# State-space stage of a decoder trunk: Toeplitz rows as long runs in two buffers, products of three, a scan step of two operations, column groups

## The edit

- The Toeplitz tile has a new order of axes (token, pair, channel) with the chunk's tokens stored backwards, so that a row of responses goes to a partition as one run. It has two buffers, `toep_a` and `toep_b`, each filled once by SyncE alone; `toep_b` shares its memory with the tokens of the stage's beginning (`x4`, `h4`).
- ScalarE clears `toep_a`, `state_diag` and `toep_b` in the first part of the stage, and loads the table for GELU there; VectorE no longer clears.
- Complex products with the powers are formed by three products, not four, with the sums and differences of real and imaginary parts; the sum of C's two parts is made by TensorE.
- A scan step writes its products beside the chunk's input in `xin` and adds three values with one reduction.
- The outputs of a round lie in one bank, in four groups of 32 columns of the TensorE array (inside products) or two of 64 (carried products and turning). The last round is turned after the first part of the gated projection.
- GpSimd's first low parts of the weights wait for the states; weight tiles 2 and 3 are loaded after the second round's outputs and the others after the fourth's.

The diff, cut to its core:

```diff
@@ -162,49 +162,51 @@
...
-        toep = ss("toep", [P, 2, 2 * QP, P])
...
+        toep_a = ss("toep_a", [P, 2, CH, 2 * QP, C])
...
+        toep_b = ss("toep_b", [P, 2, CH, 2 * QP, C])
+        toep = (toep_a, toep_b)
+        tokens = toep_b[:, :, :, :, :].rearrange("p h t i c -> p (h t i c)")
+        x4 = tokens[:, 0:CH * D // 4].rearrange("p (s d) -> p s d", s=CH)
+        h4 = tokens[:, CH * D // 4:].rearrange("p (g s c) -> p g s c", g=C, s=CH)
...
-        xin = ss("xin", [P, 2, PAIRS, NCH])
...
+        xin = ss("xin", [P, 1 + NCH, 2, PAIRS])
+        state = bp[:, 0, :, :, :, :].rearrange("p r i s c -> p (r i s c)").rearrange(
+            "p (r i n) -> p r i n", r=2, i=PAIRS)
...
+        gain_raw = tmp_p[0:G, P:2 * P].rearrange("g (s c) -> g s c", s=CH)
+        y_out = tmp_p[:, :].rearrange("p (b t i) -> p b t i", b=2, t=CH)
...
+        RE, SUM, DIFF, IM = 0, 1, 2, 3
+        pw = ss("pw", [P, 4, KP, PAIRS])
+        c_sum = ss("c_sum", [P, PAIRS, C])
+        b_sum = ss("b_sum", [P, PAIRS, C])
...
@@ -441,12 +444,13 @@
...
-        def toeplitz_rows(eng, q, first):
-            for s in range(first, CH, 2):
+        def toeplitz_rows(eng, k):
+            for s in range(CH):
+                at = (CH - 1 - s) * C
                 for h in range(2):
-                    eng.dma_start(toep[s * C:(s + 1) * C, h, :, s * C:P],
-                                  kern[q // 2][h * C:(h + 1) * C, :, 0:P - s * C]).then_inc(toep_in, 16)
+                    eng.dma_start(toep[k][at:at + C, h, s:CH, :, :], kern[k][h * C:(h + 1) * C, 0:CH - s, :, :]
+                                  ).then_inc(toep_in[k], 16)
...
@@ -527,13 +531,16 @@
...
             sp.wait_ge(toep_zeroed, 1)
-            for q in range(0, ROUNDS, 2):
-                sp.wait_ge(kern_sb, 2 * (q + 2))
-                if q:
-                    sp.wait_ge(inside_done, q)
-                toeplitz_rows(sp, q, 0)
-            sp.wait_ge(yT_ps, ROUNDS)
-            for n in range(EARLY, FIRST_FFN):
+            sp.wait_ge(toep_b_zeroed, 1)
+            for k in range(2):
+                sp.wait_ge(kern_sb, 4 * (k + 1))
+                toeplitz_rows(sp, k)
+            sp.wait_ge(inside_done, 2)
+            sp.wait_ge(y_ps, 2)
+            for n in range(EARLY, 4):
+                load_static(n)
+            sp.wait_ge(y_ps, ROUNDS)
+            for n in range(4, FIRST_FFN):
                 load_static(n)
                 if n == FIRST_FFN - 1:
                     load_gain(norm_ffn_g[0:1, :])
@@ -668,25 +675,26 @@
...
+                step(pool.tensor_tensor(t, c_of(c_sum), p_of(RE), ALU.mult))
+                g = gk[:, q, 0, :, 1:KP, :]
+                step(pool.tensor_tensor(g, c_of(c_neg[:, 1, :, :]), p_of(SUM), ALU.mult))
+                step(pool.tensor_tensor(g, g, t, ALU.subtract))
...
-                step(pool.tensor_tensor(g, c_of(0), p_of(1), ALU.mult))
-                step(pool.tensor_tensor(t, c_of(1), p_of(0), ALU.mult))
-                step(pool.tensor_tensor(g, g, t, ALU.add))
-                g = gk[:, q, 0, :, 1:KP, :]
-                step(pool.tensor_tensor(g, c_of(0), p_of(0), ALU.mult))
-                step(pool.tensor_tensor(t, c_of(1), p_of(1), ALU.mult))
-                pool.tensor_tensor(g, t, g, ALU.subtract).then_inc(gk_im, 1)
+                step(pool.tensor_tensor(g, c_of(c_neg[:, 0, :, :]), p_of(DIFF), ALU.mult))
+                pool.tensor_tensor(g, g, t, ALU.add).then_inc(gk_im, 1)
...
             for p in range(PART_SLOTS):
-                if p == 2:
-                    pool.wait_ge(state_ready, 2)
-                    pool.wait_ge(toep_in, 16 * 2 * CH)
+                if p == 0:
+                    pool.wait_ge(state_bottom, ROUNDS)
+                    pool.wait_ge(toep_in[0], 16 * 2 * CH)
                 split_lo(pool, Before, p)
...
@@ -726,6 +734,13 @@
...
+            def clear(o, done):
+                activation(o, ones[:, 0:NCH].unsqueeze(1).to_broadcast([P, 4 * PAIRS, NCH]), ACT.Copy, scale=0.0
+                           ).then_inc(done, 1)
+            clear(toep_a[:, :, :, :, :].rearrange("p h t i c -> p (h t i c)").rearrange("p (a n) -> p a n", n=NCH),
+                  toep_zeroed)
...
@@ -748,17 +763,24 @@
...
+            act_e.wait_ge(pe_prep, 4)
+            activation(c_sum[:, :, :].rearrange("p i c -> p (i c)"), bank(3), ACT.Copy, scale=-1.0
+                       ).then_inc(c_sum_ready, 1)
+            clear(state_diag[:, :, :, :, :].rearrange("p r i h n -> p (r i h) n"), diag_zeroed)
...
+            act_e.wait_ge(bb_ready, 2)
+            activation(bb[:, 1, :, :].rearrange("p i c -> p (i c)"), bank(3), ACT.Copy).then_inc(bb_copied, 1)
+            act_e.wait_ge(bb_copied, 1)
...
@@ -766,19 +788,22 @@
...
+            act_e.wait_ge(u_ps, 4)
+            clear(tokens.rearrange("p (a n) -> p a n", n=NCH), toep_b_zeroed)
+            activation(small[:, 24:25], eps[:, :], ACT.Gelu_apprx_tanh)
...
                 act_e.wait_ge(xin_ps, q + 1)
-                activation(xin[:, :, q * QP:(q + 1) * QP, :], bank(6 + q % 2).rearrange("p (r i n) -> p r i n", r=2, i=QP),
-                           ACT.Copy).then_inc(xin_sb, 1)
+                activation(xin[:, 1:1 + NCH, :, q * QP:(q + 1) * QP].rearrange("p n r i -> p r i n"),
+                           bank(6 + q % 2).rearrange("p (r i n) -> p r i n", r=2, i=QP), ACT.Copy).then_inc(xin_sb, 1)
...
@@ -786,34 +811,24 @@
...
-            act_e.wait_ge(toep_zeroed, 1)
             for q in range(ROUNDS):
                 responses(q)
-                if q % 2:
-                    act_e.wait_ge(kern_sb, 2 * (q + 1))
-                    if q > 1:
-                        act_e.wait_ge(inside_done, q - 1)
-                    toeplitz_rows(act_e, q - 1, 1)
-            activation(state_diag[:, :, :, :, :].rearrange("p r i h n -> p (r i h) n"),
-                       ones[:, 0:NCH].unsqueeze(1).to_broadcast([P, 4 * PAIRS, NCH]), ACT.Copy, scale=0.0
-                       ).then_inc(diag_zeroed, 1)
-            act_e.wait_ge(diag_zeroed, 1)
-            activation(small[:, 24:25], eps[:, :], ACT.Gelu_apprx_tanh)
...
@@ -1102,7 +1117,6 @@
...
-            dve.memset(toep[:, :, :, :], 0.0).then_inc(toep_zeroed, 1)
...
@@ -1146,120 +1160,122 @@
...
+            tt(pw[:, SUM, 1:KP, :], pw[:, RE, 1:KP, :], pw[:, IM, 1:KP, :], add)
+            tt(pw[:, DIFF, 1:KP, :], pw[:, IM, 1:KP, :], pw[:, RE, 1:KP, :], sub).then_inc(pw_ready, 1)
...
-            tt(bb[:, 1, :, :], bb[:, 1, :, :], t, add).then_inc(bb_ready, 1)
...
+            dve.wait_ge(c_sum_ready, 1)
+            tt(b_im, bb[:, 1, :, :], t, add).then_inc(bb_ready, 1)
             dve.wait_ge(bb_ready, 1)
+            tt(b_sum[:, :, :], bb[:, 0, :, :], b_im, add).then_inc(bb_ready, 1)
...
+            dve.wait_ge(bb_copied, 1)
...
-                step(tt(o, b_of(0), p_of(r), mul))
-                step(tt(t, b_of(1), p_of(1 - r), mul))
-                done = bp_im if r else bp_re
-                tt(o, o, t, add if r else sub).then_inc(done, 1)
-                dve.wait_ge(done, q + 1)
...
+                step(tt(k, b_of(b_sum), p_of(RE), mul))
+                for r, done in ((0, bp_re), (1, bp_im)):
+                    if q >= 2:
+                        dve.wait_ge(bt_ps, 4 * (q - 2) + 2 * r + 2)
+                    o = bp[:, q % 2, r, :, 1:CH, :]
+                    step(tt(o, b_of(bb[:, 1 - r, :, :]), p_of(DIFF if r else SUM), mul))
+                    (tt(o, o, k, add) if r else tt(o, k, o, sub)).then_inc(done, 1)
+                    dve.wait_ge(done, q + 1)
...
-            p_out = bank(2).rearrange("p (r k i) -> p r k i", r=2, k=CH)
-            step(dve.tensor_copy(p_out, pw[:, :, 1:KP, :]))
...
+            step(tt(k, c_of(c_sum), p_of(RE), mul))
+            for r in range(2):
                 g = gk[:, q, r, :, 1:KP, :]
-                step(tt(g, c_of(0), p_of(r), mul))
-                step(tt(t, c_of(1), p_of(1 - r), mul))
-                (tt(g, g, t, add) if r else tt(g, t, g, sub)).then_inc(gk_last, 1)
-                dve.wait_ge(gk_last, 2 - r)
+                step(tt(g, c_of(c_neg[:, 1 - r, :, :]), p_of(DIFF if r else SUM), mul))
+                (tt(g, g, k, add) if r else tt(g, g, k, sub)).then_inc(gk_last, 1)
+                dve.wait_ge(gk_last, r + 1)
...
             for n in range(1, NCH - 1):
-                done = 3 * (n - 1)
+                done = 2 * (n - 1)
                 for k, lane in enumerate(lanes):
                     i = slice(k * HP, (k + 1) * HP)
                     if n > 1:
                         dve.wait_ge(lane, done)
-                    tt(prod[:, k, :, :, :], carry[:, :, :, i],
+                    tt(xin[:, n - 1:n + 1, :, i].rearrange("p z o i -> p o z i"), carry[:, :, :, i],
                        state[:, :, i, n].unsqueeze(1).to_broadcast([P, 2, 2, HP]), mul).then_inc(lane, 1)
                 for k, lane in enumerate(lanes):
+                    i = slice(k * HP, (k + 1) * HP)
```

(165 more changed lines are left out.)

85 lines of the change are left out of this document (27 added, 58 removed).

## The computation

```python
def per_sequence(ub):
    ug = ub.astype(f32).reshape(L, SSM_GROUPS, SSM_GROUP)
    x_re = jnp.einsum('lgc,gpc->lgp', ug, bb_re)
    x_im = jnp.einsum('lgc,gpc->lgp', ug, bb_im)
    ...
    _, _, s_re, s_im = lax.associative_scan(combine, (a_re_l, a_im_l, x_re, x_im), axis=0)
    y = jnp.einsum('lgp,gcp->lgc', s_re, cr) - jnp.einsum('lgp,gcp->lgc', s_im, ci)
    return y.reshape(L, D_MODEL)
...
y = y + d_skip.astype(f32) * u.astype(f32)
...
a, g = jnp.split(jax.nn.gelu(y) @ ssm_w_glu[j], 2, axis=-1)
x = x + a * jax.nn.sigmoid(g)
```

## The kernel as it stood

| | us |
|---|---|
| median of 3 runs | 1387.09 (1386.47 to 1390.42) |
| the profiled execution, its own time | 1389.68 |
| its span in the profile | 1388.0 |
| TensorE busy | 1256.0 (90%) |
| VectorE busy | 1042.4 (75%) |
| ScalarE busy | 860.3 (62%) |
| GpSimd busy | 72.9 (5%) |
| mean granted TensorE clock | 0.951 |

### Profiler output for the unedited kernel

The page is one execution under the profiler, slowest core; times in us unless marked ns, Lnnn a source line. Parts: engine busy times, 40 slices in busy tenths (PEclk is TensorE's granted clock), DMA queues, the critical chain, the costliest instruction groups (busy, mean ns, idle before and its releaser), DMA issues.

```text
span 1388.0 us, 19656 instructions
## 1 busy us (share of the span) xinstructions
PE 1256.0 (90%) x6608; PEld 1076.0 (78%) x6608; DVE 1042.4 (75%) x1344; ACT 860.3 (62%) x1070; POOL 72.9 (5%) x76
## 2 busy tenths in 40 slices
PE   2856979999989668799999999999999999999995
PEld 1845868888779546679889889889888888898894
DVE  8962565555454765588998898898898898989994
ACT  4413554444444544377877787777777777768783
POOL 4910400000000000100000000000000000000000
PEclk9987999999989958699999999999999999999997
DMA  6031997555264012199999999999999999999950
GB/s 123 32 42 29 319 376 237 183 186 191 77 233 176 1 62 91 65 376 386 344 332 375 348 325 356 371 323 355 371 332 352 355 352 347 337 375 341 338 210 32
DMA packets 135849, 348.99 MB, mean 251 GB/s; under 512 B 30256, under 2 KB 63152, under 8 KB 124336
## 3 DMA queue, kind: packets, MB, share of 16 engines
q1 hardware_dynamic: 131440, 347.22, 70.1%
q10 hardware_dynamic: 4352, 1.05, 0.6%
HBM read 343.25 MB, written 2.62 MB: 249 GB/s over the span
## 4 chain that ended last, share of the span: by engine, by line
PE 86%; DVE 7%; ACT 3%; issue 2%; ACTq 1%; DVEq 0%
PE ps L1828 25%; PE ps L1830 25%; PE ps L1829 25%; PE ps L1661 3%; PE ps L2053 2%; ACTq L448 1%; PE ps L1778 1%; PE ps L1742 1%; PE ps L2094 1%; PE ps L2095 1%; PE ps L1765 1%; DVE ps L1211 1%; DVE bp L1213 1%; DVE bp L1210 1%; DVE xn L1294 0%
## 5 line engine op out<-in xcount | busy, mean ns | idle before, releaser
L441 DVE TENSOR_TENSOR lo<-raw,hi 128x1024 fp32r<-128x1024 f32 (+1 forms) x668 | 753.9, 1173 | 218.6 <-ACT hi L435 200.5
L435 ACT ACTIVATE hi<-raw 128x1024 fp32r<-128x1024 f32 (+1 forms) x674 | 674.4, 1019 | 315.9 <-PE ps L1830 310.9
L1828 PE MATMUL ps<-hi,xeT_hi 128*128 128x512 f32 (+1 forms) x768 | 289.3, 377 | 2.4 <-issue 2.4
L1830 PE MATMUL ps<-hi,xeT_lo 128*128 128x512 f32 (+1 forms) x768 | 286.0, 372 | 0.0
L1829 PE MATMUL ps<-lo,xeT_hi 128*128 128x512 f32 (+1 forms) x768 | 286.0, 372 | 0.0
L1828 PEld LDWEIGHTS ps<-hi,xeT_hi 128*128 128x128 f32 x768 | 145.2, 189 | 22.4 <-issue 2.6
L1830 PEld LDWEIGHTS ps<-hi,xeT_lo 128*128 128x128 f32 x768 | 144.8, 189 | 20.5
L1829 PEld LDWEIGHTS ps<-lo,xeT_hi 128*128 128x128 f32 x768 | 145.0, 189 | 19.9
L1828 PE MATMUL ps<-hi,turned_hi 128*128 128x512 f32 x352 | 137.6, 391 | 2.7 <-issue 2.7
L1830 PE MATMUL ps<-hi,turned_lo 128*128 128x512 f32 x352 | 138.0, 392 | 0.0
L1829 PE MATMUL ps<-lo,turned_hi 128*128 128x512 f32 x352 | 137.8, 392 | 0.0
(11 more groups left out here) (290 smaller groups left out, 1355.7 us busy)
## 6 DMA issues: line engine op xcount, KB each, us to landing
raw<-in_moe_w_gate_up_dram SPq DMA_DIRECT2D x256, 512.0 KB, 6.0
raw<-in_moe_w_down_dram SPq DMA_DIRECT2D x88, 1024.0 KB, 6.6
raw<-in_moe_w_gate_up_dram SPq DMA_DIRECT2D x128, 384.0 KB, 4.1
raw<-in_ffn_w_gate_up_dram SPq DMA_DIRECT2D x44, 512.0 KB, 8.1
raw<-in_attn_w_qkv_dram SPq DMA_DIRECT2D x24, 512.0 KB, 4.6
raw<-in_ffn_w_down_dram SPq DMA_DIRECT2D x22, 512.0 KB, 4.6
raw<-in_ssm_w_glu_dram SPq DMA_DIRECT2D x16, 512.0 KB, 7.4
raw<-in_attn_w_o_dram SPq DMA_DIRECT2D x8, 512.0 KB, 11.7
```

What stands on the lines that cost most here:

```text
L435: nc.scalar.activation(hi[at.slot(p)][:, 0:at.width(p)], raw[r][:, cols], ACT.Copy).then_inc(hi_ready, 1)
L441: dve.tensor_tensor(lo[at.slot(p)][:, 0:at.width(p)], raw[r][:, cols], hi[at.slot(p)][:, 0:at.width(p)].bitcast(F32), ALU.subtract).then_i ...
L1828: mm(o, left[0], right[0], start=first, stop=False)
L1830: return mm(o, left[1], right[0], start=False, stop=last)
```

## Measured

Faster: a run takes 2.3% less time than it did.

The changed kernel takes 1355.93 us (median of 4 runs, 1352.91 to 1356.62) against 1386.93 us of the kernel before in the same comparison: 31.0 us less, ratio 0.9767, 95% interval 0.9745 to 0.9789. That lies in the predicted range, 6.9 us above the predicted 1349.

A forecast was written before the change was run, and what follows sets the result against it. The prediction took a chain of waits, not one engine, as the bound, VectorE's being next: carried products at about 85 us plus about 16 put the projection near 101, about 38 us reaching the end: 1349 us, range 1341 to 1362.

The forecast's parts named there:

- The old chain: Second half's Toeplitz rows issued from 100.4 us, then ScalarE's clearing and table load; claimed to go, carried products starting at 116.15 before.
- The next chain: After the old chain, VectorE's powers, last responses and scan were claimed to bound the stretch, with states near 84 us.
- the scan: VectorE's state scan: start about 3 us earlier, near 64 us, and about 20 us long instead of 25.3.
- Carried products at 85 us: TensorE's carried products claimed to start at about 85 us, 31 us earlier, once the states are ready near 84.
- 24 us to the projection would become 16: From first carried product to gated projection: 24.1 us to about 16, by column groups and one transpose moved later.
- The shorter rounds: Output rounds of about 7 us: column groups nearly halve carried products (3.7 us) and inside products (twice 1.3 us).
- The second buffer's issues: Issue of the second buffer's Toeplitz rows, put at up to 10 us on one queue, holding the rounds a little.
- The projection near 101 us, 38 us kept: Gated projection claimed to start near 101 us instead of 140.3, with about 38 us reaching the kernel's end.
- The weights' stream: Weight loads behind the projection's start, claimed to move along with it, so that about 38 us reach the end.

## Afterwards

### Why the prediction was right or wrong

The measured gain of 31.0 us (1386.93 to 1355.93) has no single cause. The largest part shown by one experiment is the order of the work around ScalarE's queue and the single Toeplitz buffer. With the old order put back into the changed kernel (two queues as before, the second filling after the first's use, clearing and table load behind it) it took 1365.55 us, 11.7 us more by the ratios. That edit also puts the rows back on two queues; beside the changed kernel with its rows issued by two queues (1349.09 us) it is 16.5 us more. With only ScalarE's order improved in the kernel before, that took 1375.95 us, 13.0 us less. The rest, 23.4 us, stays with the old order in place. Most of it is seen in the traces of the kernel before and of the changed kernel with the old order, as the projection starts at 140.3 in one and 119.6 us in the other. Their chains of waits, 60 to 145 us, first of the kernel before:

```profile
...
63.22 1.86 PE ps L1742 x16
...
74.59 0.76 ACTq L448
...
84.94 0.60 ACT bp L719
...
95.00 0.33 PE ps L1761
...
```

```profile
...
63.90 1.91 PE ps L1773 x16
...
72.95 0.63 ACTq L452
...
80.96 0.60 ACT bp L729
...
87.72 0.32 PE ps L1787
...
90.50 0.51 ACTq L452
...
```

| stretch, us | before | changed, old order |
|---|---|---|
| start of the responses | 63.22 | 63.90 |
| both halves of the responses (TensorE) | 11.4 + 10.1 | 9.1 + 6.8 |
| both fillings' issues | 10.4 + 10.0 | 8.0 + 7.8 |
| inside products, rounds 0 and 1 | 5.4 | 2.8 |
| clearing to first carried product | 5.7 | 5.7 |
| first carried product to projection | 24.2 | 15.6 |

So 11.2 us (2.6 + 8.6) come in the output rounds, 5.6 in the responses, which now alternate between two PSUM banks and no longer wait for each copy, and 4.6 in the issues; the responses start 0.7 later, which leaves 20.7 us at the projection. The other 3 us lie behind it (1247.7 us there in one execution, 1244.3 in the other), and no run says why. That alternating the column groups is a cause of the first was shown by itself: with the halves in turn the kernel took 1357.80 instead of 1353.31 us. The response banks and the longer runs were not tried alone, and neither were the products of three.

Point by point:

- The old chain (second filling, clearing, table load) would go. Right, and shown by the two runs above.
- The next chain would be VectorE's: powers, last responses, scan. This is the step that failed. The times were good: the scan was forecast to start near 64 and end near 84 us and ran from 64.28 to 85.29, 0.70 us a step where it took 0.84. But it is off the path. The new chain is TensorE's responses, then SyncE's 32 issues, 73.15 to 95.5 us, then the DMAs' landing. With the scan put back to six instructions, states 4.2 us later, the kernel took 1352.46 us, within the spread of the changed one. The forecast asked what else the carried products need, the states, and left out that they stand behind the inside products, which need the first buffer, and that the rows of the second buffer queue up behind those of the first.
- Carried products at 85 us. Measured 89.01. The first buffer's rows, 10.6 us of issues, let TensorE start at 84.98, and the inside products of two rounds come first. These 4 us cost nothing by themselves: an earlier start would only have lengthened the wait for the second buffer, which was there at 96.80.
- 24 us to the projection would become 16. Measured 19.1 (89.01 to 108.07). The shorter rounds came about as forecast, 3.7 to 1.90 us for a round's carried products and about 2.6 to 1.3 for the inside ones: where nothing waits and the clock is full, as with rows issued by two queues, the stretch takes 12.9 us (90.02 to 102.91). The other 6 are the wait for the second buffer, 3.0 us, and round 2 at the lower clock behind it, 7.1 us instead of 4.2 (96.80 to 103.92 in this profile, 96.45 to 100.67 in the quicker execution of the same kernel). Against the measured 12.9 the forecast of 16 left about 3 us for the first, and it had no term for the second. The second buffer's issues were put at up to 10 us; they take 11.7, and begin only at 83.8 because the first buffer's 10.6 stand ahead of them in the same queue. Issuing the rows from two queues removed that wait and brought 1349.09 us, the time that was forecast for one queue; that the two agree is chance.
- The projection near 101 us, 38 us kept. The forecast's own terms, 85 + 16 = 101 against 140.3, make 39 us, one more than it counted. Measured 32.2 at the projection (140.30 to 108.07) in that run, 31.0 at the end. The weights' stream, forecast to move along, did: the stretch behind is 1246.2 us against 1247.7.

### What to carry to other kernels

When a change takes a chain away, list every input of the first instruction behind it, and of the instructions ahead of it in its queue; the next chain was a DMA queue here, though VectorE was the busier engine. Count DMA issues as work of the queue that issues them: 32 issues, most of 0.59 us, and the gaps between them were 22 us here, and longer runs did not shorten a filling once all its issues stood in one queue. Place clears and table loads ahead of an engine's long waits, and alternate small products between column groups; here the order alone made 4.5 us.

### What the runs showed of the hardware

- How long a DMA's issue takes goes with the length of its runs and with the queues at work. On two queues, issues of rows in runs of 64 to 512 bytes took 1.0 to 1.1 us (medians; 0.56 to 2.5), those in runs of 1 to 8 KB 0.6 to 0.9 us (medians, in the changed kernel with the old order); on one queue the latter took 0.59. A filling of 16 DMAs took 10.0 to 10.4 us of issuing on two queues with short runs, 7.8 to 8.0 on two with long runs, and 10.6 and 11.7 on one with long runs.
- One program has two groups of times, 1351.2 to 1352.9 and 1355.5 to 1356.6 us. The two profiled executions differ by the clock that TensorE is granted after a wait of 3 us: 3.00 us in the slower one, then mostly the lower level, and 3.05 us in the quicker one, then the full level. The kernel with the slower scan waited 1.46 us and its round 2 ran at the full clock (1.01 and 1.90 us); as the quicker execution did so behind the longer wait, the shorter wait isn't shown to be the reason. Between two programs with such a wait, one execution of each can mislead by 4 us.
